# Loading the first data of the next block ahead of the block boundary, in a three-stage decoder kernel

### Which function is being tuned?

```python
q, k, v (two groups) = split(rmsnorm(x) @ w_in)        # partial rotary on q and k
lam = exp(sum(lambda_q1*lambda_k1)) - exp(sum(lambda_q2*lambda_k2)) + 0.2
oa  = merge of three dilated causal windows (128,1) (512,4) (2048,16), 8 heads of 64
ob  = rmsnorm((softmax(q1 k1) - lam * softmax(q2 k2)) @ v) * 0.8      # 4 heads of 128
h   = x + concat(oa, ob) @ w_out
y   = rmsnorm(h + relu(rmsnorm(h) @ w_up)**2 @ w_down)
```

### What was edited?

Buffers and semaphores that two blocks share are made in `build` and passed in `keep`. In `project`, SyncE loads the first 128 key columns, the whole first query block and the bias of the near windows before it stores the last prompt tile. In `attend`, the key block 0 is loaded whole by one transfer, the lambda products move from the start of the block to the prompt steps `u` = 1 and 2, the first columns of `w_out` are loaded at step `NU - 12`, cast by ScalarE at `NU - 3` and subtracted by VectorE at `NU - 2` into the first query buffers, and the first four parts of the mix are loaded into the first cache-key buffer when its last keys are turned. `mlp` no longer loads and splits these; its small constants and `per_token` lie in kept buffers. The core of the diff:

```diff
@@ -191,6 +191,17 @@
                             sp.wait_ge(w_ready[(k - 2) // NG], (k - 2) % NG * PIECES + j + 1)
                         sp.dma_start(piece(w_raw[k % 2], j), piece(w_cols[k], j)).then_inc(w_landed[k % 2][j], 16)
 
+                def first_loads():
+
+                    pairs = lambda name, cols: io[name][0, :, :, cols].rearrange("(m d) f n -> (d f) m n", m=2)
+                    sp.dma_start(keep["first_k"][:].bitcast(F32), pairs("kT", slice(0, P))).then_inc(keep["first_in"], 16)
+                    sp.dma_start(keep["q_pair"][:].bitcast(F32), pairs("qT", slice(0, 512))).then_inc(keep["first_in"], 16)
+                    for f in range(2):
+                        half = io["qT"][0, :, 1 - f, 0:512].rearrange("(m d) n -> d m n", m=2)
+                        sp.dma_start(keep["q_swap"][f::2].bitcast(F32), half).then_inc(keep["first_in"], 16)
+                    sp.wait_ge(x_turned, 2 * NTT)
+                    sp.dma_start(keep["lead"][:, 0:2 * P], io["bias_near"]).then_inc(keep["first_in"], 16)
+
                 def prologue():
                     for b in range(2):
                         sp.sem_inc(stored[b], 1)
@@ -205,6 +216,10 @@
                     if h == 0 and not (isinstance(it, int) and it >= NT - 1):
                         sp.wait_ge(xs_ready, n + 1)
                         load(after(after(it)), b)
+                    if isinstance(it, int) and h and it == NT - 1:
+                        sp.wait_ge(stored[0], 1 + 96 * (NT - 1) + 16 * 2 * ND)
+                        sp.wait_ge(stored[1], 1 + 96 * NT)
+                        first_loads()
                     if h == 0:
                         sp.wait_ge(xT_ready, n * 2 + 2)
...
@@ -464,6 +479,7 @@
 
 
 
+MLP_W = 416
 CH = 8
 SL = 4
...
@@ -709,8 +725,7 @@
 
         turned = sem("turned")
         copied = [sem("copied_scalar"), sem("copied_vector")]
-        near_bias_in, far_bias_in = sem("b_near_bias_in"), sem("b_far_bias_in")
-        first_in = sem("b_first_in")
+        far_bias_in = sem("b_far_bias_in")
         lam_in, lam_ready = sem("b_lam_in"), sem("b_lam_ready")
...
@@ -819,23 +835,22 @@
 
             @block.sync
             def _(sp):
-                def load_q(n, at=0, end=512, landed=None):
+                def load_q(n):
                     if n >= 2 * NP * 4:
...
@@ -884,10 +899,25 @@
                     if h < 2 * NCH:
                         load_half(sp, h, ck[h % HK], ("k_cache", "ka_state", "ka_win"), ck_in[h % HK])
 
+                def load_first_mix():
+
+                    for i in range(OB):
+                        sp.wait_ge(o_out[i], 16 * NDIL // OB)
+                    sp.dma_start(keep["loads"][:, 0:NP * MLP_W].rearrange("p (c n) -> p c n", c=NP),
+                                 io["mixT"][0:NP, :, 0:MLP_W].rearrange("c p n -> p c n")).then_inc(keep["first_mix_in"], 16)
+
+                def load_first_cols():
+
+                    sp.wait_ge(o_copied, NDIL)
+                    sp.dma_start(keep["lead"][:, :].rearrange("p (c n) -> p c n", c=KC), io["w_out"].rearrange(
+                        "(c p) n -> p c n", p=P)[:, :, 0:P]).then_inc(keep["cols_ready"], 16)
+
                 def prompt():
                     for u in range(-AHEAD, NU):
                         x = scored(u)
                         for j in steps(u):
+                            if j == 0 and u == NU - 12:
+                                load_first_cols()
                             if x is not None and j < n_parts(x):
                                 if x == DIFF0 - 1 or (not is_diff(x) and x % 8 == 7) or (
                                         is_diff(x) and x % 4 == 3 and j == n_parts(x) - 1):
@@ -941,6 +971,9 @@
                                 if h + HK < 2 * NCH:
                                     sp.wait_ge(turned, turn_cache_no[(*which, e)] + 1)
                                     load_keys(h + HK)
+                                elif h % HK == 0:
+                                    sp.wait_ge(turned, turn_cache_no[(*which, e)] + 1)
+                                    load_first_mix()
                             yield
                     yield from keys((0, 0), range(EV))
                     for n in range(ND):
@@ -953,13 +986,9 @@
                             yield from keys(chunk_after(n, c), range(4, EV))
 
                 sp.dma_start(table[:], io["page_table"]).then_inc(table_in, 16)
-                load_k(0, 0, P, first_in)
-                load_q(0, 0, P, first_in)
-                sp.dma_start(bias_near[:], io["bias_near"]).then_inc(near_bias_in, 16)
-                load_k(0, P)
-                load_q(0, P)
+                load_k(0)
                 load_v(0)
-                sp.dma_start(bias_class[:], io["bias_class"]).then_inc(far_bias_in, 16)
+                sp.dma_start(bias_class, io["bias_class"]).then_inc(far_bias_in, 16)
...
@@ -1031,11 +1060,11 @@
                     kc = qc // 4 * 4 + (j if is_diff(u) else level(u))
                     a = qc % QB
                     if u == 0:
-                        pe.wait_ge(first_in, 16 * 4)
+                        pe.wait_ge(keep["first_in"], 16 * 5)
                     elif is_diff(u) or u % 8 == 0 or u == 1:
                         pe.wait_ge(k_in[kc % KB], 16 * (kc // KB + 1))
                     if j == 0 and u:
-                        pe.wait_ge(q_in[a], 48 * (qc // QB + 1))
+                        wait(pe, q_in[a], 48 * (qc // QB + (a > 0)))
                     pieces = key_pieces(u, j)
                     for mp in range(2):
                         wait(pe, s_used, 2 * n - 1 + mp if n else 0)
...
@@ -1046,7 +1075,7 @@
                                     keys = k_pair[:, mp, slot, :].rearrange("k b (t r j) -> k (b t) r j", t=4, r=4)[:, :, pick, :]
                                 else:
                                     rows = x[a][:, mp, tile_of(u) % 4 * P:(tile_of(u) % 4 + 1) * P]
-                                    keys = k_pair[:, mp, slot, pick]
+                                    keys = k_pair[:, mp, slot, pick] if u else keep["first_k"][:, mp, :]
                                 ins = nc.tensor.matmul(s_ps[mp][:, at:at + cols], rows, keys, start=(i == 0), stop=(i == 1))
                         ins.then_inc(s_full, 1)
...
@@ -1324,10 +1353,18 @@
                                     copy_inverse((u - DIFF0) // OT)
                             if (j == 1 or (j == 0 and last)) and x is not None:
                                 exps(x, 1)
+                            if u == LAMBDA_AT[0]:
+                                act.wait_ge(lam_ready, 1)
+                                nc.scalar.activation(lam_exp[:], lam_sum[:], ACT.Exp).then_inc(lam_ready, 1)
                             if j == 0 and 0 <= u < DIFF0 and u % 8 == 4:
                                 take_near(u // 8)
                             if j == 0 and group_end(u + 1) is not None:
                                 factors(group_end(u + 1))
+                            if j == 0 and u == NU - 3:
+                                act.wait_ge(keep["cols_ready"], 16)
+                                act.wait_ge(s_full, 2 * part0[NU - 4])
+                                nc.scalar.copy(keep["q_pair"][:].rearrange("p m n -> p (m n)"),
+                                               keep["lead"][:]).then_inc(keep["cols_ready"], 1)
                             yield
 
                 def copy_keys(which, es):
@@ -1380,27 +1417,30 @@
                             yield
                             yield from copy_keys(chunk_after(n, c), range(4, EV))
 
-                act.wait_ge(lam_ready, 1)
-                nc.scalar.activation(lam_exp[:], lam_sum[:], ACT.Exp).then_inc(lam_ready, 1)
                 together(prompt(), decode())
 
             @block.vector
             def _(dve):
                 link = linker(dve, vec, Count(0))
                 nc.vector.memset(q_rows[:].rearrange("p a b c -> p (a b c)"), 0.0).then_inc(q_zero, 1)
-                dve.wait_ge(lam_in, 16)
-                link(nc.vector.tensor_tensor(lam_prod[:].rearrange("p a n -> p (a n)"), lam_rows[:, 0:2 * HD],
-                                             lam_rows[:, 2 * HD:4 * HD], ALU.mult))
-                nc.vector.tensor_reduce(lam_sum[:], lam_prod[:], AX.X, ALU.add).then_inc(lam_ready, 1)
-                dve.wait_ge(lam_ready, 2)
-                link(nc.vector.tensor_scalar(keep["neg_lam"][:], lam_exp[:, 1:2], -LAMBDA_INIT, None, ALU.add))
-                link(nc.vector.tensor_tensor(keep["neg_lam"][:], keep["neg_lam"][:], lam_exp[:, 0:1], ALU.subtract))
+
+                def lambda_sums():
+                    dve.wait_ge(lam_in, 16)
+                    link(nc.vector.tensor_tensor(o[1][:, 4 * HD:6 * HD], lam_rows[:, 0:2 * HD],
+                                                 lam_rows[:, 2 * HD:4 * HD], ALU.mult))
+                    nc.vector.tensor_reduce(lam_sum[:], lam_prod[:], AX.X, ALU.add).then_inc(lam_ready, 1)
+
```

(131 more changed lines are left out.)

### What does the profiler show before the change?

The page is one execution under the profiler, slowest core; times in us unless marked ns, Lnnn a source line. Parts: engine busy times, 40 slices in busy tenths (PEclk is TensorE's granted clock), DMA queues, the critical chain, the costliest instruction groups (busy, mean ns, idle before and its releaser), DMA issues. The chain is left out here.

```text
span 3719.7 us, 67206 instructions
## 1 busy us (share of the span) xinstructions
PE 3561.8 (96%) x23274; PEld 3110.8 (84%) x23274; DVE 2205.0 (59%) x4715; ACT 1548.4 (42%) x2980; POOL 354.7 (10%) x668
## 2 busy tenths in 40 slices
PE   8999998899999999999898999999999999999998
PEld 7887885677777676777677999999999999999998
DVE  5443111455555666666675667666676757676665
ACT  3222111455555545445454444444354434444432
POOL 0000000122222222222220000000000000000000
PEclk9999999899999999999999999999999999999999
DMA  6556444898988979787874655365465546554552
GB/s 216 170 170 208 144 144 141 277 318 273 314 278 285 321 239 315 239 298 254 273 255 132 199 168 173 120 222 164 125 198 188 159 129 194 169 169 131 186 161 92
DMA packets 549420, 763.35 MB, mean 205 GB/s; under 512 B 51928, under 2 KB 362968, under 8 KB 547833
## 3 DMA queue, kind: packets, MB, share of 16 engines
q1 hardware_dynamic: 499769, 543.01, 46.2%
q0 software_dynamic: 48768, 216.05, 17.0%
q10 hardware_dynamic: 576, 0.35, 0.0%
HBM read 674.46 MB, written 151.65 MB: 222 GB/s over the span
## 5 line engine op out<-in xcount | busy, mean ns | idle before, releaser
L2279 DVE TENSOR_TENSOR d_y<-d_y,d_dps 128x416 f32<-128x416 f32 x640 | 370.2, 585 | 232.2 <-PE d_dps L1904 232.2
L1902 PE MATMUL d_dps<-d_u_hi,d_down_hi 128*128 128x416 f32 x1280 | 457.6, 357 | 11.7 <-DVE d_y L2279 11.7
L1904 PE MATMUL d_ups<-d_h_hi,d_up_lo 128*128 128x416 f32 x1280 | 451.8, 353 | 0.0
L1904 PE MATMUL d_dps<-d_u_hi,d_down_lo 128*128 128x416 f32 x1280 | 451.6, 353 | 0.0
L1902 PE MATMUL d_ups<-d_h_hi,d_up_hi 128*128 128x416 f32 x1280 | 449.9, 352 | 0.0
L1903 PE MATMUL d_dps<-d_u_lo,d_down_hi 128*128 128x416 f32 x1280 | 446.9, 349 | 0.0
L1903 PE MATMUL d_ups<-d_h_lo,d_up_hi 128*128 128x416 f32 x1280 | 446.7, 349 | 0.0
L806 POOL DMA_DIRECT2D c_v<-in_v_cache x512 | 275.7, 538 | 917.3 <-issue 917.3
L1157 PE MATMUL turn<-ident,c_k 128*128 128x128 f32 x2304 | 317.6, 280 | 27.2 <-DMA c_k<-in_k_cache 9.4
L446 PE MATMUL a_zps<-a_w_hi,a_xT_hi 128*128 128x512 f32 (+1 forms) x816 | 325.7, 399 | 2.1 <-DVE a_xT_lo L340 2.1
L448 PE MATMUL a_zps<-a_w_hi,a_xT_lo 128*128 128x512 f32 (+1 forms) x816 | 325.3, 399 | 0.0
(11 more groups left out here) (221 smaller groups left out, 6631.9 us busy)
## 6 DMA issues: line engine op xcount, KB each, us to landing
c_k<-in_k_cache SPq DMA_DIRECT2D x512, 256.0 KB, 4.2
c_v<-in_v_cache POOLq DMA_DIRECT2D x512, 256.0 KB, 4.8
d_up_raw<-in_w_up SPq DMA_DIRECT2D x160, 512.0 KB, 4.3
d_down_raw<-in_w_down SPq DMA_DIRECT2D x80, 1024.0 KB, 5.4
out_ka_win<-in_ka_state POOLq DMA_DIRECT2D x32, 832.0 KB, 5.6
out_va_win<-in_va_state POOLq DMA_DIRECT2D x32, 832.0 KB, 5.2
d_up_raw<-in_w_out SPq DMA_DIRECT2D x39, 512.0 KB, 4.2
b_k_pair<-kT SPq DMA_DIRECT2D x31, 512.0 KB, 7.7
```

Source lines behind the costliest of these rows:

```text
L1902: nc.tensor.matmul(dst, w_hi, x_hi, start=first, stop=False)
L1904: return nc.tensor.matmul(dst, w_lo, x_hi, start=False, stop=last)
L2279: nc.vector.tensor_tensor(part, part, d_ps[k % DB][:, 0:W], ALU.add).then_inc(d_used, 1)
```

### How fast was the old version?

| | before |
|---|---|
| time, median of 3 runs (lowest, highest) | 3727.57 us (3727.4, 3733.72) |
| profiled execution: time, span | 3721.39 us, 3719.7 us |
| TensorE busy | 3561.8 us, 96% |
| VectorE, ScalarE busy | 59%, 42% |
| TensorE busy, 629.4 to 660 us | 12.89 of 30.60 us, granted clock 0.56 |
| TensorE busy, 1987 to 2018 us | 16.38 of 31.00 us, granted clock 0.72 |
| TensorE busy, 1900 to 1987 us | 81.86 of 87.00 us; VectorE 53.02, ScalarE 41.89 |
| DMA share, 660 to 760 us and 760 to 900 us | 0.89 and 0.89 |
| TensorE's longest wait for cache keys, 665 to 900 us | 7.7 us |
| first key block at the start of `attend`, from issue to landing | 128 columns 2.5 us, the other 384 columns 4.9 us |
| key blocks of 512 columns in 650 to 740 us, to landing | 6.0 us |
| lambda row, from issue to landing | 5.9 us |

### What did the forecast say?

The prediction took TensorE, busy for 96% of the span, to bound the time inside the stages, so idle removed at two block boundaries comes off the end: 10 + 5, less 2, about 13 us, giving 3714 us, range 3705 to 3723.

### Did it help?

The kernel needs nearly the same time, 0.27% less.

The changed kernel takes 3718.79 us, median of 13 runs (3706.13 to 3722.31), against 3727.57 us for the kernel before in 13 runs (3722.09 to 3733.72). The ratio is 0.9973 with a 95% interval of 0.9964 to 0.9982: faster by 10.1 us (0.27% of 3727.57), between 7 and 13 us.

A forecast was written before the change was run, and what follows sets the result against it.

The forecast's parts named there:

- the start of attention: First block boundary, into attention: second scores start near 637.5 instead of 647.84 us, about 10 us gained.
- the second boundary: Where attention ends and the last block begins: first product near 1992 us, 5 us sooner; counted as 5 us.
- 1 or 2 us: After attention's start: bias and cache keys come only about 5 us sooner; stretches with DMA at 0.89 may take this back.
- the tail: Last three steps of attention: the 1.0 us cast and 1.2 us subtraction may cost TensorE up to 1.5 us.
- The rival on record: In attention, earlier TensorE meets later cache keys and the tail's chain stretches several us: about 3735 us; slower 0.03.
- 10 + 5 less 2: Whole kernel: 10 us at the first boundary plus 5 at the second, less 2, about 13 us faster.

### Why was the prediction right, and the step that was wrong?

The forecast was 3714 us, 13 us faster, within 3705 to 3723 us. The kernel took 3718.8 us, and the ratio of 0.9973 means 10.1 us (7 to 13; 8.8 between the medians). Direction and range held; one term of the sum did not. The total is near partly by luck: the start of attention was priced too high and the second boundary a little too low.

**The main cause of the measured outcome.** The gain is mainly that of the second boundary, where the last block finds its first columns split and its first mix loaded. With this part alone the kernel was 7.8 us faster (ratio 0.9979, 0.9970 to 0.9988); with the early start of attention alone only 2.6 us (0.9993, 0.9982 to 1.0003), although TensorE's second scores start 11.3 us sooner there. The start's lead is swallowed in an exchange of row maxima through DRAM: SyncE issues its store only after loads that stand ahead of it, full DMA engines land it late, and SyncE, which waits for it in order, loads nothing in that time. With the exchange issued by ScalarE in both kernels, so that SyncE does not wait, the change was worth about 18 us in place of 10; the intervals of this comparison (11 to 25 and 7 to 13 us) overlap.

**Right: what the start of attention gains.** The second scores were forecast for about 637.5 us and started at 636.57 instead of 647.84, 4.7 us after the whole key block was issued. That VectorE, held by the lambda row, kept TensorE waiting 10.7 us before is true as well.

**Wrong: what becomes of it.** The forecast let full DMA stretches take back "1 or 2 us" of ten. It saw that cache keys and bias would come only about 5 us sooner, but did not let this bound the gain. The transfer that mattered was the exchange of row maxima. What its 8 KB store needs was ready 11.45 us sooner than before (643.62 and 655.07 us). But SyncE, busy with the loads ahead of it, issued the store only 5.15 us sooner (655.05 and 660.20 us). It landed beside twelve loads of cache values (3 MB) that GpSimd issued from 650 to 664 us and took 13.68 in place of 10.45 us, so its reading began only 1.92 us sooner (668.73 and 670.65 us). VectorE's wait for it grew from 4.84 to 11.99 us, for the next group from 2.29 to 6.23 us, and after 105 us nothing of the lead was left in the trace. With the lambda wait put back alone, the second scores came 5 us later, VectorE's wait became 4.6 us shorter, and no loss showed in the time (ratio 0.9971, 0.9960 to 0.9983). Holding the 3 MB of value loads back until the exchange had landed cut the store's landing from 13.68 to 5.17 us and gave about 7.5 us more.

While SyncE waits for that store it issues nothing. From 668 to 672 us the DMA engines moved 2 GB/s; before they moved 21 GB/s from 670 to 674 us. A wait of TensorE for cache keys near 731 us (7.74 us here, 7.71 us before) goes with it: it is there in all five traces in which SyncE sees the first store land after 10 us or more, and in none of the three others. With the exchange issued by ScalarE this wait vanished and the kernel was 22.7 us faster than before (3708.31 us; by its interval 17 to 29), while the same edit on the kernel before gave 4.8 us.

With the exchange on ScalarE, its store went out 10.3 us sooner and landed in 4.8 us, but its four small loads, issued at 657.56 us beside SyncE's and GpSimd's (376 GB/s), took 8.9 us to land in place of 2.1, so the maxima were used only 2.4 us sooner. The Trainium skill says in "DMA: Bandwidth & Descriptors", section "Issuing engines are not separate DMA queues", that transfers from ScalarE, SyncE and GpSimd end up on the same 16 DMA engines and interleave there. The slow landing of these four loads agrees with it.

**Right in kind, a little low: the second boundary.** Forecast were 5 us from the first product of the last block on, with heads and second columns 4 to 6 us sooner. In the trace the first product came 5.2 us, the heads' squares 6.1 us and the second columns' product 6.7 us sooner after attention's end. The timed run with this part alone gave 7.8 us (4.5 to 11.2).

**Too cautious: the tail.** Up to 1.5 us was set aside for the cast and the subtraction in the last three steps of attention. Both lie in the last 52 us of attention (at 1951.91 and 1968.85 us). From the cache scores ahead of them to VectorE's last tile, the kernel before and the kernel with the early start alone, which lack both operations, take 51.84 us; the changed kernel and the one with the second boundary alone take 51.85 and 51.84 us. They cost nothing.

The rival on record, later cache keys and a stretched tail for a slower kernel, did not come: the key wait near 731 us stayed as it was, and these last 52 us were not stretched.

So the sum of 10 + 5 less 2 should have been, by the runs of the parts, about 3 + 8.

### What carries over to other kernels?

An earlier start is worth only what the next thing of fixed time lets through. Before counting it, follow the transfers that are issued after it, small ones on a round trip above all, and ask whether they are tied to the engine that starts sooner, to the loads that stand ahead of them in the issuing engine's order, or to a DMA backlog. Here, in a stretch with a DMA share of 0.9, the last two took 9.5 of the 11.45 us. An issuing engine that waits in order for a store to land also holds every load behind it, so the price of that wait can turn up 60 us later as a wait for something else: give such a round trip an issuer that has nothing else to load, and hold back bulk loads that are not needed yet.

### What did the runs show of the hardware that was not expected?

An 8 KB store took 13.68 us until SyncE saw it land, with a DMA share of 0.90 (302 GB/s) from 650 to 668 us, and 5.17 us when 3 MB of other loads were held back. The share alone does not set this time: with the exchange on ScalarE in the kernel before, the same store landed in 5.9 us, from 654.9 us on, at a share of 0.99 (290 GB/s), where SyncE's, issued at 660.20 us, took 10.45 us. Queue and moment both differ there, and no run separates them. Four 2 KB loads of the maxima took 2.1 us (median) to land while the DMA engines were otherwise nearly idle (668.73 us), and 8.9 us at 376 GB/s (657.56 us, issued by ScalarE).

From the fifth cache scores on the traces of the two kernels keep the same distance for tens of microseconds and then step by 1.1 to 1.6 us, either way, five times in attention. No run looked for the cause. It stays open; with a few smaller ones the steps sum to 3.5 us in this pair and are part of why single traces differ less, or more, than the medians.
